# A hybrid decoder layer on eight cores: gate products move from GpSimd to VectorE, and four pieces of work change their place

## The chip, the cores and the metric

One Trainium2 chip, eight cores. Each core runs the same program on its own batch element and none of them talks to another. The metric is the device time in microseconds of the slowest core, as the median of several executions. Engines are called by the names of the profile: PE (TensorE), DVE (VectorE), ACT (ScalarE), POOL (GpSimd), SP (SyncE).

## The reference

One decoder layer for x of 2048 tokens by 1024 channels per core, cut to what matters here:

```python
h = rms_norm(x, norm_mix)                       # "n1"
q_a, k_a, v_a, q_r, f_r, i_r, g_r = split(h @ w_in)
A = rms_norm(sliding_window_attention(rotary(q_a), rotary(k_a), v_a, sinks))   # 8 heads, window 128
f = lb + (1 - lb) * sigmoid(f_r)                # gated recurrence, 4 heads of 128, chunks of 64
key = 1 - f; b = cumsum(log f) in each chunk; qf = silu(q_r)
scores(t, s) = sum_d qf[t] exp(b[t]) * key[s] exp(-b[s])      # s <= t
state = exp(b_last) * state + (key * exp(b_last - b))^T @ i_r
R = rms_norm(scores @ i_r + qf exp(b) @ state) * silu(g_r)
x = x + concat(A, R) @ w_out
x = x + cross_attention(rms_norm(x), rms_norm(mem)) # "n2"; 256 memory tokens, 4 heads
x = x + swiglu(rms_norm(x))                     # "n3", 2816 hidden
y = rms_norm(x)                                 # "fin"
```

## The kernel before

The residual x is held transposed in on-chip memory, in four token groups of 512 (`M.X[0..3]`). The first stage (norm, projections, window attention, recurrence) runs in eight **halves** `hi = 0..7`, two per token group. A half takes two of the sixteen recurrence items `a = 2*hi`, `b = 2*hi+1` (an item is one head of one group) through their projections and gates, finishes the two items of the half before (`c`, `d`), and does two blocks of 128 queries of window attention, `n0` and `n1`. Behind the halves stand the cross attention (16 items, `x_scores`, `x_fill`) and three thirds of the feed-forward block, which are nearly pure matmul.

Each engine has its own program in program order, written out by hand (`half(hi)` in each of `pe_program`, `act_program`, `dve_program`, `pool_program`); there is no scheduler. Semaphores tie them, kept by two helpers: `Tally` counts an engine's ticks, `Buf.take` waits until a buffer's last user gave it back. So an engine that waits holds everything behind it in its own program.

Each half has ten **slots** on PE for work that fills its waits: `slots(hi)` says what stands in them. `hv` is a value projection of the recurrence (`hg("v", i)`, L453, 32 matmuls of 128 columns, evicted by ACT); `wout` an output projection (L494, added to x by DVE, L1396); `kv` the projection of the memory (only half 2, two weight units each); `xa` the product of the cross attention's query weights with the keys (only half 7: "score weights", L544, evicted by ACT L1120 and by DVE L1318 in turn); `k`, `v`, `qr`, `q0` to `q3` the window attention's projections for the next group. All of these and the gate projections take their PSUM bank from a rotation of three (`Plan.dense`): the bank of a product is that of the product three turns back, and PE waits until that one is evicted.

For each item the gates are made so: ACT makes the key (`TH`), silu of q (`SQ`) and log f (`LG`); DVE scans `LG` (L1452); ACT makes `EN` = exp(-b) (L1045) and `LG` = exp(b) (L1046, `hg_exp`); then `hg_gate` on POOL makes `KT` = TH*EN (L1708) and `QT` = SQ*LG (L1713). POOL also issues every weight DMA (L1701, `load`), into a ring of six slots. A load waits until its slot's last user on PE is through. In a half POOL issues up to ten of the half's units, then makes the gates of `a`, issues four more, makes the gates of `b`, and issues the rest.

In the window attention ACT takes exp of the scores (`E`, L1068, two buffers), DVE masks them (`PT`, L1461), PE multiplies with V (L704) and with ones (L712), ACT turns the sum into `DEN`, DVE multiplies (`AT`, L1471, which frees the bank of the next block's product). `half_norm` on DVE scales x by its norm into `H` (L1300), for halves 1, 2, 4 and 7, in pairs between the masks (in half 1 in one go).

At the program's start the DVE makes the rotary angles (`tables(0, 0..7)`, L1344 to L1366, on the positions that SP loads), then scales x into `H` (`scaled("n1", 0, ...)`), then rotates k and qr (`rope`, L1374 to L1382). ACT, in its order, makes the norm's root (`NR`, L943 and L946), then sine and cosine (`sin_tables`, L1002 and L1003, which wait for the last step of the angles), then copies the projection k out (L993), v, and so on. PE projects k, v, then `swap`s k (L482, which waits for ACT's copy of k), then projects qr (into the bank of k, which `rope("k")` gives back), q0 to q3. POOL issues the first weight when x's chunk 6 has landed.

## Time and profile before

| | |
|---|---|
| median of 3 executions | 1005.34 us (1003.9 to 1005.96) |
| the profiled execution | 1001.46 us, span of its slowest core 1000.3 us |
| spans of the eight cores | 996.4 to 1000.3 us |
| mean granted PE clock of the cores | 0.983 to 0.990 |
| busy shares of the slowest core | PE 93%, DVE 49%, ACT 43%, POOL 20% |
| the eight halves | from 41 us to about 349 us of the span |

In all views a time is microseconds from the span's start. "idle before" is an engine's idle time ahead of an instruction, and "<-" names what ended it. The granted clock (PEclk) is in shares of 2.4 GHz, so 0.50 is 1.2 GHz. When an instruction waits for several things, the profile names the one that came last by its records.

### The profile page before, as it was taken

The page shows a single profiled execution, that of the slowest core. Times are in us where ns is not written, and L with a number is a line of the kernel's source. Part 1 is how long each engine was busy: PE and PEld are TensorE (multiplying, and loading weights), DVE is VectorE, ACT ScalarE, POOL GpSimd, SP SyncE. Part 2 cuts the span into 40 slices and gives each one's busy share as a digit, 9 for nine tenths or more (in the row PEclk, how much of TensorE's full clock was granted, in tenths as well). Part 3 has the DMA queues.
Part 4 walks back from the last instruction along what each step waited for, and adds up shares of the span by engine and source line. Part 5 has one row for each costly group of instructions (what it writes and reads, how often), then busy time and mean ns, then how long its engine had stood idle before and what let it go on. Part 6 is the DMA issues. An engine that isn't in the chain of part 4 may idle for free.

```text
span 1000.3 us, 17171 instructions; the slowest of 8 cores (996.4 to 1000.3 us)
## 1 busy us (share of the span) xinstructions
PE 931.4 (93%) x5180; PEld 454.9 (45%) x5270; DVE 485.8 (49%) x840; ACT 428.0 (43%) x767; POOL 196.7 (20%) x343
## 2 busy tenths in 40 slices
PE   3888989999999689899999999999999999999996
PEld 0444555455455244344444444444444444444444
DVE  4258677597575764456465211343112343221377
ACT  4478867977777546455543111000111000111343
POOL 4055353453443441100012100000000000000000
PEclk9988999999999899999999999999999999999998
DMA  7993478544552584300028322221222321000026
GB/s 148 180 212 111 84 125 237 105 68 115 112 80 60 105 138 75 53 1 1 1 42 127 63 43 34 39 38 28 43 36 30 50 37 28 1 1 1 1 108 230
DMA packets 41559, 74.89 MB, mean 75 GB/s; under 512 B 3968, under 2 KB 9856, under 8 KB 41344
## 3 DMA queue, kind: packets, MB, share of 16 engines
q0 software_dynamic: 25488, 45.82, 29.4%
q1 hardware_dynamic: 15984, 27.96, 8.7%
q8 instruction: 49, 0.80, 0.3%
q14 instruction: 38, 0.31, 0.1%
HBM read 109.48 MB, written 9.44 MB: 119 GB/s over the span
## 4 chain that ended last, share of the span: by engine, by line
PE 83%; DVE 5%; issue 5%; ACT 4%; DMA 2%; SPq 1%; POOL 0%; DVEq 0%; ACTq 0%; POOLq 0%
PE PS L913 30%; PE PS L494 15%; PE PS L440 11%; PE PS L796 6%; PE PS L582 5%; PE PS L883 4%; PE PS L453 3%; PE PS L416 2%; DVE X L1680 1%; DVE H L1300 1%; DVE PT L1461 1%; DMA T<-pos 1%; PE PS L704 1%; DMA W<-wu 1%; PE PS L527 1%
## 5 line engine op out<-in xcount | busy, mean ns | idle before, releaser
L913 PE MATMUL PS<-HTF,W 128*128 128x512 bf16 x1379 | 303.2, 379 | 2.2 <-DVE HTF L1300 0.7
L913 PEld LDWEIGHTS PS<-HTF,W 128*128 128x128 bf16 x1408 | 137.7, 98 | 167.2 <-issue 1.4
L1265 ACT ACTIVATE GS<-PS 128x512 f32<-128x512 f32 x88 | 52.5, 597 | 345.6 <-PE PS L913 345.5
L1701 POOL DMA_DIRECT2D W<-wu x174 | 93.2, 546 | 528.8 <-PE PS L913 188.1
L1653 DVE TENSOR_TENSOR HID<-PS,GS 128x512 bf16<-128x512 f32 x88 | 60.9, 692 | 232.7 <-PE PS L913 232.2
L440 PE MATMUL PS<-H,W 128*128 128x512 bf16 x554 | 136.5, 386 | 11.2 <-DVE H L1300 7.8
L1387 DVE TENSOR_TENSOR X<-PS,X 128x512 f32<-128x512 f32 x96 | 66.3, 691 | 95.4 <-PE PS L494 58.4
L494 PE MATMUL PS<-HID,W 128*128 128x512 bf16 x471 | 103.5, 379 | 0.5
L440 PEld LDWEIGHTS PS<-H,W 128*128 128x128 bf16 x576 | 53.9, 98 | 73.7 <-issue 19.8
L494 PEld LDWEIGHTS PS<-HID,W 128*128 128x128 bf16 x480 | 47.0, 98 | 56.6
L1723 POOL TENSOR_SCALAR SGB<-ST,LG 128x128 bf16<-128x128 f32 x112 | 46.3, 413 | 83.8 <-DVE ST L1423 70.4
L796 PE MATMUL PS<-H,W 128*128 128x512 bf16 x252 | 59.6, 386 | 2.6 <-DVE H L1300 2.3
L582 PE MATMUL PS<-XO,W 128*128 128x512 bf16 x251 | 58.9, 379 | 1.1 <-DVE XO L1619 0.9
L953 ACT ACTIVATE NQ<-X 128x512 bf16<-128x512 f32 x96 | 55.1, 619 | 6.0 <-DMA X<-xT 2.6
L1300 DVE SCALAR_TENSOR_TENSOR H<-X,PRM,NR 128x512 bf16<-128x512 f32 x64 | 52.5, 867 | 3.8 <-ACT NR L946 3.8
L883 PE MATMUL PS<-HID,W 128*128 128x512 bf16 (+1 forms) x276 | 50.2, 336 | 0.8 <-DVE X L1671 0.5
L1461 DVE TENSOR_TENSOR PT<-E,CB 128x512 bf16<-128x512 bf16 x62 | 39.1, 658 | 12.8 <-ACT E L1068 11.7
L796 PEld LDWEIGHTS PS<-H,W 128*128 128x128 bf16 x256 | 25.3, 99 | 34.6 <-issue 6.1
L453 PE MATMUL PS<-W,H 128*128 128x128 bf16 x640 | 40.6, 226 | 0.0
L453 PEld LDWEIGHTS PS<-W,H 128*128 128x128 bf16 x640 | 38.9, 102 | 2.7 <-issue 1.3
L582 PEld LDWEIGHTS PS<-XO,W 128*128 128x128 bf16 x256 | 25.0, 98 | 31.4 <-issue 1.6
L416 PE MATMUL PS<-NQ,CB 128*128 128x512 bf16 x95 | 28.0, 396 | 11.3 <-DMA CB<-cst 9.3
(137 smaller groups left out, 1040.2 us busy)
## 6 DMA issues: line engine op xcount, KB each, us to landing
W<-wu POOLq DMA_DIRECT2D x158, 256.0 KB, 5.7
X<-xT SPq DMA_DIRECT2D x12, 1024.0 KB, 12.6
yT<-X SPq DMA_DIRECT2D x6, 1024.0 KB, 4.3
...
```

The lines of the kernel that those rows point to most:

```text
L440: mm = pe.matmul(M.PS[pb][:, :], lhsT=w[:, c * 128:(c + 1) * 128], rhs=h[:, c, :], start=c == 0, stop=c == 7)
L453: mm = pe.matmul(M.PS[pb][:, tt * 128:(tt + 1) * 128], lhsT=h[:, c, tt * 128:(tt + 1) * 128], rhs=w[:, c * 128:(c + 1) * 128], start=c == ...
L494: mm = pe.matmul(M.PS[pb][:, :], lhsT=w[:, c * 128:(c + 1) * 128], rhs=src(c), start=c == 0, stop=c == nk - 1)
L582: mm = pe.matmul(M.PS[pb][:, :], lhsT=M.W[:, BSLOT[c], m * 128:(m + 1) * 128], rhs=M.XO[g % 2][:, c, :], start=c == 0, stop=c == 7)
L796: mm = pe.matmul(M.PS[pb][:, :], lhsT=M.W[:, ASLOT[c], a0:a0 + 128], rhs=M.H1[g % 2][:, c, :], start=c == 0, stop=c == 7)
L883: mm = pe.matmul(M.PS[pb][:, 0:n], lhsT=w[:, c * 128:(c + 1) * 128], rhs=M.HID[:, c, g * G + t0:g * G + t0 + n], start=c == 0, stop=c == l ...
L913: mm = pe.matmul(M.PS[pb][:, :], lhsT=w[:, c * 128:(c + 1) * 128], rhs=M.HTF[g][:, c, :], start=c == 0, stop=c == 7)
L953: act.activation(out=M.NQ[b][:, 0:ncol], in_=src, func=AF.Square).then_inc(*T["act_sq"].tick((tag, g, c)))
L1300: dve.scalar_tensor_tensor(out=dst[:, c, 0:ncol], in0=src[:, c, 0:ncol], scalar=M.PRM[:, col:col + 1], in1=M.NR[:, 0:ncol], op0=ALU.mult, ...
L1387: dve.tensor_tensor(out=M.X[g][:, m, :], in0=M.PS[pb][:, :], in1=M.X[g][:, m, :], op=ALU.add).then_inc(*T["dve_x"].tick(key))
L1653: dve.tensor_tensor(out=M.HID[:, jj, g * G:(g + 1) * G], in0=M.PS[pa + 1][:, :], in1=M.GS[pair % 2][:, :], op=ALU.mult).then_inc(*T["dve_m ...
L1701: pool.dma_start(out=dst, in_=M.wu[unit_of(key), :, 0:n]).then_inc(*T["w%d" % s].tick())
```

## The change

Five edits:

1. **Gate products on VectorE.** `hg_gate` moves from POOL to DVE: 32 `tensor_tensor` of 128x512 (two per item). The gates of `a` stand behind the mask of (n0, 1), those of `b` behind the mask of (n1, 0).
2. **Weight issue free of gates.** POOL issues a half's units from the ninth on in one row.
3. **Score products in pairs of banks.** In half 7 the four `xa` of four banks each become eight of two banks each, and a slot may hold two pieces of work; ACT's and DVE's evictions are split likewise.
4. **Value projections.** In half 0 the two `hv` move from slots 1 and 5 to slots 4 and 7, behind the score matmuls (L686) of n0 and behind those of (n1, 1).
5. **x scaled ahead of tables.** At the start DVE makes four of the eight steps of the angles, scales x, and makes the other four. POOL's first weight waits for x's chunk 5 and no longer for chunk 6.

```diff
     if hi == 7:
-        xa, wo = [("xa", h) for h in range(4)], [("wout", 2, m) for m in range(4)]
-        return [v[0], xa[0], wo[0], v[1], xa[1], wo[1], xa[2], wo[2], xa[3], wo[3]]
+        xa, wo = [("xa", p) for p in range(8)], [("wout", 2, m) for m in range(4)]
+        return [v[0], xa[0], [wo[0], xa[1]], v[1], xa[2], [wo[1], xa[3]], xa[4], [wo[2], xa[5]], xa[6], [wo[3], xa[7]]]
     if hi == 0:
-        return [None, v[0], None, None, None, v[1], None, None, None, None]
+        return [None, None, None, None, v[0], None, None, v[1], None, None]
...
-    def xa(h):
-
-        if h == 0:
+    def xa(p):
+
+        h, part = divmod(p, 2)
+        if p == 0:
             pe.wait_ge(*T["in_xk"].at(0))
         w = [weight(("xq", 2 * h + k)) for k in range(2)]
-        for b in range(4):
+        for b in (2 * part, 2 * part + 1):
...
+    def hg_gate(i):
+        j, t = i % 2, T["dve_gate"]
+        dve.wait_ge(*T["act_gate"].at(("p", i)))
+        dve.wait_ge(*P.kt[j].take(("kt", i), ("am", i - 2)))
+        dve.tensor_tensor(out=M.KT[j][:, :], in0=M.TH[j][:, :], in1=M.EN[j][:, :], op=ALU.mult).then_inc(*t.tick())
...
+        dve.wait_ge(*P.qt[j].take(("qt", i)))
+        dve.tensor_tensor(out=M.QT[j][:, :], in0=M.SQ[j][:, :], in1=M.LG[j][:, :], op=ALU.mult).then_inc(*t.tick())
...
         swa_mask(n0, 1)
+        hg_gate(a)
         slot(hi, 4)
...
         swa_mask(n1, 0)
+        hg_gate(b)
         if hi != 1:
             half_norm(hi, ALL[2:4])
         swa_att(n0)
...
-    for k in range(8):
+    for k in range(4):
         tables(0, k)
     dve.wait_ge(*P.h1[0].take(("n1", 0)))
     for c in ALL:
         dve.wait_ge(*T["in_x0%d" % c].at(0))
     scaled("n1", 0, ALL, M.X[0], M.H1[0])
+    for k in range(4, 8):
+        tables(0, k)
     rope("k", 0)
...
-        for key in lst[8:10]:
+        for key in lst[8:]:
             load(key)
-        hg_gate(a)
-        for key in lst[10:14]:
-            load(key)
-        hg_gate(b)
-        for key in lst[14:]:
-            load(key)
...
-    pool.wait_ge(*T["in_x06"].at(0))
+    pool.wait_ge(*T["in_x05"].at(0))
```

The order of the instructions shows at three places what moves. In these rows the number behind a name is a buffer's, and line numbers of the changed kernel differ from those of the kernel before. First the DVE at the program's start: angles (CAST, TENSOR_SCALAR, SIN, COS) and the scaling of x into H, before and then changed.

```order
L1350 CAST T_59<-T_60 128x512
L1353 CAST SIN<-T_59 128x512
L1356 TENSOR_TENSOR SIN<-T_60,SIN 128x512
L1357 TENSOR_SCALAR T_60<-T_60 128x512
L1360 CAST T_59<-T_60 128x512
L1363 CAST COS<-T_59 128x512
L1366 TENSOR_TENSOR COS<-T_60,COS 128x512
L1300 SCALAR_TENSOR_TENSOR H_48<-X_43,PRM,NR 128x512 x8
L1374 TENSOR_TENSOR T_59<-PS,COS 128x512
```

```order
L1360 CAST T_59<-T_60 128x512
L1363 CAST SIN<-T_59 128x512
L1310 SCALAR_TENSOR_TENSOR H_48<-X_43,PRM,NR 128x512 x8
L1366 TENSOR_TENSOR SIN<-T_60,SIN 128x512
L1367 TENSOR_SCALAR T_60<-T_60 128x512
L1370 CAST T_59<-T_60 128x512
L1373 CAST COS<-T_59 128x512
L1376 TENSOR_TENSOR COS<-T_60,COS 128x512
L1384 TENSOR_TENSOR T_59<-PS,COS 128x512
```

The eight scalings now stand ahead of the last five instructions of the angles; the first instruction of the rotation of k still stands behind both.

Then POOL in half 2, where the slots hold the eight `kv` of two units each: from the states' carries (SGC) to the first state of the next half (SGB), before and then changed.

```order
L1731 TENSOR_SCALAR SGC_101<-SC_95,EB 128x128
L1731 TENSOR_SCALAR SGC_102<-SC_96,EB 128x128
L1701 DMA W<-wu 128x1024 x2
L1708 TENSOR_TENSOR KT_85<-TH_69,EN_75 128x512
L1713 TENSOR_TENSOR QT_83<-SQ_71,LG_73 128x512
L1701 DMA W<-wu 128x1024 x4
L1708 TENSOR_TENSOR KT_86<-TH_70,EN_76 128x512
L1713 TENSOR_TENSOR QT_84<-SQ_72,LG_74 128x512
L1701 DMA W<-wu 128x1024 x8
L1723 TENSOR_SCALAR SGB_97<-ST_89,LG_73 128x128
```

```order
L1745 TENSOR_SCALAR SGC_101<-SC_95,EB 128x128
L1745 TENSOR_SCALAR SGC_102<-SC_96,EB 128x128
L1728 DMA W<-wu 128x1024 x14
L1737 TENSOR_SCALAR SGB_97<-ST_89,LG_73 128x128
```

The four gate products are gone, and all fourteen loads (eight of this half, six of the next) stand in one row.

Last the DVE in half 7, from the mask of (n0, 1) to the scaling behind the mask of (n1, 0), before and then changed. CAST W<-PS is an eviction of score weights, X_45<-PS the addition of an output projection, H_48 the scaling of x.

```order
L1461 TENSOR_TENSOR PT_64<-E_66,CB 128x512
L1318 CAST W<-PS 128x2x256 x2
L1300 SCALAR_TENSOR_TENSOR H_48<-X_43,PRM,NR 128x512 x2
L1396 TENSOR_TENSOR X_45<-PS,X_45 128x512
L1461 TENSOR_TENSOR PT_61<-E_65,CB 128x512
L1461 TENSOR_TENSOR PT_62<-E_66,CB 128x512
L1300 SCALAR_TENSOR_TENSOR H_48<-X_43,PRM,NR 128x512 x2
```

```order
L1484 TENSOR_TENSOR PT_64<-E_66,CB 128x512
L1463 TENSOR_TENSOR KT_85<-TH_69,EN_75 128x512
L1468 TENSOR_TENSOR QT_83<-SQ_71,LG_73 128x512
L1328 CAST W<-PS 128x2x256
L1310 SCALAR_TENSOR_TENSOR H_48<-X_43,PRM,NR 128x512 x2
L1406 TENSOR_TENSOR X_45<-PS,X_45 128x512
L1328 CAST W<-PS 128x2x256
L1484 TENSOR_TENSOR PT_61<-E_65,CB 128x512
L1484 TENSOR_TENSOR PT_62<-E_66,CB 128x512
L1463 TENSOR_TENSOR KT_86<-TH_70,EN_76 128x512
L1468 TENSOR_TENSOR QT_84<-SQ_72,LG_74 128x512
L1310 SCALAR_TENSOR_TENSOR H_48<-X_43,PRM,NR 128x512 x2
```

Each pair of gate products stands ahead of an eviction or a scaling that stood there before, and one of the two evictions has moved behind the addition.

## Rows read from the trace of the kernel before

Columns of a window: from:to and length, then for each engine busy time (instructions), then PEclk, share of the DMA engines, GB/s.

**Rows 1.** Windows by stage: half 0, 1, 2, 3-6, 7, rest.

```profile
41.00:58.90 17.90, 12.40 (x103) 6.94 (x102) 7.07 (x9) 13.43 (x26) 7.88 (x9) 0.90 1.06 214
58.90:102.80 43.90, 39.63 (x278) 21.32 (x282) 31.72 (x57) 36.54 (x66) 20.11 (x31) 0.88 0.66 149
102.80:148.90 46.10, 41.50 (x350) 26.94 (x354) 33.68 (x61) 36.32 (x71) 22.86 (x37) 1.00 0.61 99
148.90:298.30 149.40, 142.74 (x1091) 75.84 (x1108) 108.47 (x216) 115.45 (x215) 65.44 (x111) 1.00 0.55 119
298.30:349.40 51.10, 40.63 (x302) 22.63 (x306) 34.25 (x59) 35.24 (x66) 18.02 (x31) 0.93 0.44 85
349.40:1000.30 650.90, 630.74 (x2962) 291.31 (x3017) 255.07 (x407) 174.60 (x299) 49.36 (x97) 0.99 0.26 48
```

**Rows 2.** DVE and POOL groups, 26 to 365 us: count, busy, mean ns of one.

```profile
L1461 DVE TENSOR_TENSOR PT<-E,CB 128x512 bf16<-128x512 bf16 x62 | 39.1, 658 | 12.8 <-ACT E L1068 11.7 <-issue 0.4 <-PE PS L712 0.3
L1300 DVE SCALAR_TENSOR_TENSOR H<-X,PRM,NR 128x512 bf16<-128x512 f32 x32 | 30.2, 989 | 2.3 <-ACT NR L946 2.3
L1445 DVE TENSOR_TENSOR REC<-SG,RO 128x512 bf16<-128x512 f32 x14 | 9.2, 682 | 0.0
L1713 POOL TENSOR_TENSOR QT<-SQ,LG 128x512 bf16<-128x512 f32 x16 | 22.9, 1431 | 0.0
```

**Rows 3.** Scalings of half 7, then masks of half 4: min, median, max ns.

```profile
L1300 DVE SCALAR_TENSOR_TENSOR H<-X,PRM,NR x7: 735/741/4423, 328.3 to 348.7; 128x512 bf16<-128x512 f32 x7
L1461 DVE TENSOR_TENSOR PT<-E,CB x5: 408/411/1434, 211.7 to 219.9; 128x512 bf16<-128x512 bf16 x5
```

**Rows 4.** Instructions in order of time at the start.

```profile
16.75 0.63 ACT L946 ACTIVATE NR<-NR 128x512 f32<-128x512 f32 x1
20.38 5.39 DVE L1300 SCALAR_TENSOR_TENSOR H<-X,PRM,NR 128x512 bf16<-128x512 f32 x8
20.41 1.28 ACT L1002 ACT_TABLE_LOAD   x1 [3.03 <-DVE COS L1366]
26.29 2.84 PE L453 MATMUL PS<-W,H 128*128 128x128 bf16 x32
26.59 0.58 ACT L993 CAST KA<-PS 128x512 bf16<-128x512 f32 x1 [3.64 <-PE PS L440]
28.97 0.38 PE L482 MATMUL PS<-KA,CB 128*128 128x512 bf16 x1
29.41 3.40 PE L440 MATMUL PS<-H,W 128*128 128x512 bf16 x15
```

**Rows 5.** Instructions in order of time, end of half 0 and start of half 1.

```profile
56.18 1.53 PE L704 MATMUL PS<-PT,VA 128*64 128x512 bf16 x4 [2.84 <-DVE AT L1471]
58.89 3.19 PE L440 MATMUL PS<-H,W 128*128 128x512 bf16 x7 [0.33 <-issue]
```

**Rows 6.** The window behind that wait.

```profile
56.10:62.00 5.90, 5.49 (x17) 2.18 (x19) 1.54 (x3) 2.81 (x7) 3.42 (x7) 0.50 1.03 218
```

**Rows 7.** PE's waits, 26 to 365 us: us in total, times, longest.

```profile
PE PS L704 <- DVE PT L1461: 2.0, 3, 0.8
```

**Rows 8.** Half 2 in order of time.

```profile
134.02 2.18 POOL L1701 DMA_DIRECT2D W<-wu  x4
139.82 2.18 PE L527 MATMUL PS<-MN,W 128*128 128x256 bf16 x16 [2.09 <-DMA W<-wu]
```

**Rows 9.** PE's waits in half 2.

```profile
PE PS L527 <- DMA W<-wu: 3.6, 2, 2.1
```

**Rows 10.** The weight loads of 129 to 149 us, from issue to landing.

```profile
DMA to landing us min/median/max: 5.6/7.9/9.2
```

**Rows 11.** PE's waits in half 7.

```profile
PE PS L544 <- ACT W L1120: 5.0, 4, 1.6
PE PS L544 <- DVE X L1396: 3.1, 1, 3.1
```

**Rows 12.** Half 7 in order of time: the exps of (n0, 1).

```profile
325.31 1.07 ACT L1068 ACTIVATE E<-PS 128x512 bf16<-128x512 f32 x2
```

More of the change, by code:

```diff
@@ L260, in slots, with works @@
     return v + q[0:3] + [None] + q[3:7]
+def works(hi, s):
+    work = slots(hi)[s]
+    return work if isinstance(work, list) else [work] if work else []
 def ring_units(hi):
     lst = []
-    for work in slots(hi):
-        if work and work[0] in ("kv", "xa"):
-            lst += [({"kv": "kv", "xa": "xq"}[work[0]], 2 * work[1] + k) for k in range(2)]
-        elif work and work[0] != "hv":
-            lst.append(work)
+    for s in range(10):
+        for work in works(hi, s):
+            if work[0] == "kv":
+                lst += [("kv", 2 * work[1] + k) for k in range(2)]
+            elif work[0] == "xa":
+                lst += [("xq", work[1] + k) for k in range(2 if work[1] % 2 == 0 else 0)]
+            elif work[0] != "hv":
+                lst.append(work)
     return lst
@@ L323, in __init__ @@
             "dve_h", "dve_x", "dve_rope", "dve_ang", "dve_mask", "dve_mix", "dve_scan", "dve_state", "dve_copy", "dve_set",
-            "pool_gate", "pool_state", "pool_sq",
+            "dve_gate", "pool_state", "pool_sq",
         ):
@@ L547, in xa @@
             PS[pb].fill(("xa", h, b), T["pe_proj"])
-        for k in range(2):
-            done(("xq", 2 * h + k))
-        if h == 3:
+        if part == 1:
+            for k in range(2):
+                done(("xq", 2 * h + k))
+        if p == 7:
             P.w[4].back("xk", T["pe_proj"])
@@ L1110, in kv_copy, with xa_copy @@
             copy_out(M.KV[:, 2 * p:2 * p + 2, :].rearrange("p a b -> p (a b)"), ("kv", p))
-    def xa_copy(h):
-        for b in (0, 2):
-            s = ASLOT[2 * b]
-            if h == 0:
-                for k in range(2):
-                    act.wait_ge(*P.w[s + k].take("a", held(s + k)))
-            pb = P.bank["xa", h, b]
-            act.wait_ge(*PS[pb].full(("xa", h, b)))
-            act.copy(out=M.W[:, s:s + 2, h * MEM:(h + 1) * MEM], in_=M.PS[pb][:, :].rearrange("p (a b) -> p a b", a=2)).then_inc(*T["act_copy"].tick(("xa", h, b)))
-            PS[pb].back(("xa", h, b), T["act_copy"])
+    def xa_copy(p):
+        h, b = p // 2, 2 * (p % 2)
+        s = ASLOT[2 * b]
+        if h == 0:
+            for k in range(2):
+                act.wait_ge(*P.w[s + k].take("a", held(s + k)))
+        pb = P.bank["xa", h, b]
+        act.wait_ge(*PS[pb].full(("xa", h, b)))
+        act.copy(out=M.W[:, s:s + 2, h * MEM:(h + 1) * MEM], in_=M.PS[pb][:, :].rearrange("p (a b) -> p a b", a=2)).then_inc(*T["act_copy"].tick(("xa", h, b)))
+        PS[pb].back(("xa", h, b), T["act_copy"])
     def xb_copy(h):
```

101 lines of the change are left out of this document (47 added, 54 removed).

## Prediction

> **What bounds the kernel now.** I began with busy time by stage [rows 1]. Behind half 7 PE is busy for 630.74 of 650.9 us, and no edit touches that part, so nothing is to be had there. The start and the eight halves take the first 349.4 us. In the halves PE idles for 17.90 - 12.40 = 5.5 us (half 0), 4.3 (half 1), 4.6 (half 2), 6.7 (halves 3 to 6 together) and 10.5 us (half 7). That is 31.6 us, and all that can be won, but for the clock: in halves 0, 1 and 7 the granted clock is 0.90, 0.88 and 0.93, where it is 1.00 in halves 2 to 6. Next I read what ends the idle times [rows 7, 9, 11]: in half 7 evictions by ACT (5.0 us) and a DVE addition (3.1 us in one wait), in half 2 weights (3.6 us), and 2.0 us of masks in all halves.
>
> Then why these are late. A scaling takes 741 ns in the middle and 4423 at worst; the worst stands at 328.3, beside POOL's gate products. A mask takes 411 or 1434 ns [rows 3]. The means over the halves are 989 and 658 ns [rows 2]. So a POOL product of 1431 ns stops those DVE instructions that read two on-chip tensors. The Trainium skill (SBUF — State Buffer, "SBUF: two separate sides") says that such a DVE instruction and a POOL instruction take one shared port pair, whole, in turn; by the 4423 ns the trace agrees.
>
> **The change part by part.** The sums are made against the profiled execution, 1001.46 us, which is 0.39% under the median of 1005.34.
>
> Gates on DVE. Nearest row: REC, the same shape and types, 682 ns [rows 2]. 32 x 0.682 = 21.8 us of DVE. What goes: 62 masks cost 39.1 us; at the 411 ns of an undisturbed one 25.5, so 13.6 less. 32 scalings cost 30.2 us; at 5.39 / 8 = 0.67 [rows 4] 21.6, so 8.6 less. DVE as a whole stays level (21.8 - 13.6 - 8.6 = -0.4 us), but PE waits for a mask or an addition and no longer for one that stands behind two POOL products. Bounds: the gate at 0.41 (the mask's row) gives 13 us, at 1.43 (POOL's) 46 us; I take 0.68. The gates wait for nothing new: exp(b) stands ahead of the exps whose masks DVE has just made.
>
> Start: **+3.0 us**. NR is ready at 16.75 + 0.63 = 17.4 [rows 4], and DVE has done four steps of the angles by then, so scaling starts at 17.45, not at 20.38: 2.9 us sooner. PE follows at DVE's pace and is through with k and v 2.9 us sooner, near 26.2 for 29.1. But sine and cosine are wanted by an ACT that copies k only after them. The second four steps (17.45 to 20.33 before) now end at 17.45 + 5.39 + 2.9 = 25.8; table load 1.28 and two functions bring 28.4, and the copy of k 29.0 (was 27.2). The swap cannot be sooner than it was (28.97), and qr waits for the bank that the rotation of k gives back, 29.0 + 0.07 + 0.7 = 29.85, where it began at 29.41: 0.45 us later. Between 26.2 and 29.85 PE has one matmul. After an idle time of 2.84 us in half 0 PE was granted 0.50 for the 5.9 us behind it [rows 5, 6]; after 2.09 us in half 2 it kept 1.00 [rows 8, 1]. 3.65 us is beyond both, so I expect 0.50 for some 5 us of full load, which costs half, 2.55 us. Bounds: 0.45 (no fall) to 3.5 (a fall of 6 us). The earlier first weight is covered; it only lets PE start at 18.2, and its use ends in the same wait.
>
> Half 0: **-3.1**. Before, the masks and AT of the last block stood beside POOL's four products; PE idled 2.84 us for AT [rows 5] and then ran at 0.50 [rows 6]. Now the masks cost 0.41, the gates of `a` fall into DVE's wait for exps, and the second value projection stands in PE's wait. Two masks that are 0.7 to 1.0 cheaper each, less the 1.4 us of the gates of `b` ahead of AT, which POOL's neighbourhood no longer stretches, leave about half of the 2.84: 1.4 us. The seven matmuls of 3.19 us are then at 3.40 / 15 = 0.227 each [rows 4, 5], 1.6 for 3.19, and with the wait of 0.33 shortened a little 1.7. If the clock falls here anyway, or the gates eat the masks' gain, the 3.1 is nothing.
>
> Half 1: **-0.8**. Memory squares on POOL still stand beside the first masks. The masks of (n0, 1) end 1.9 us sooner, and PE's wait of 0.8 ends [rows 7]; the gates of `a` (1.4) take the rest of it.
>
> Half 2: **-3.7**. POOL's four loads at 134.02 stood straight behind the gates of `a`, two products of 1.43 us [rows 2, 8], and PE waited for the first of them until 139.82, 5.8 us behind its issue, the shortest landing being 5.6 [rows 10]. Without the products alone they go out 2.9 us sooner, more than the 2.09 us of the wait, and sooner yet where the slots are free before. The other wait (3.6 - 2.1 = 1.5, [rows 9]) hangs on the loads behind the gates of `b` and goes in the same way. AT, behind the gates of `b`, comes into view with 0.3 us; masks and additions give 0.4: 3.6 + 0.4 - 0.3 = 3.7. Bounds: 0 (landings of 9.2) to 4.6, the whole idle time.
>
> Halves 3 to 6: **-1.0**. Half of the 6.7 us is not masks. Halves 3 and 5 win 0.7 each; 0.7 is the 2.0 us of mask waits [rows 7] less half 1's 0.8, over two, and a little for the eviction chain. In half 4 DVE also has additions and scalings; two gates of 0.68 ahead of AT are one more than the cheaper masks pay for, and I put PE's share at 0.4, a loss. Half 6 is level. Bounds: -3 to +2.
>
> Half 7: **-6.8**. PE's waits of 5.0 and 3.1 us are four evictions asked of a rotation of three banks, and an addition behind a scaling of 4.4 us [rows 11, 3]. In pairs of banks PE has other work between. What is left is DVE in a row. From the first mask of (n0, 1) to the last addition it has 6 masks x 0.41 = 2.5, 8 scalings x 0.67 = 5.4, and 15 of about 0.68 (4 gates, 5 evictions, 3 additions, 2 AT, 1 REC) = 10.2: 18.1 us without a gap. It starts when the first exp ends, 325.9 before [rows 12] and some 1.4 sooner now, 324.5. So the last addition, which frees the bank of the next half's first product, is done at 342.6, and that product began at 349.4. PE's own waits stay under 2 us, so the clock holds. Bounds: -4.0 (no earlier start, 0.1 more for each instruction) to -8.5 (PE's idle less 2).
>
> Sum: +3.0 - 3.1 - 0.8 - 3.7 - 1.0 - 6.8 = **-12.4 us**, 989.1 of 1001.46; from the median **993.0 us**.
>
> **The rivals.** (B) The start costs only its 0.45 us since the clock holds on the slowest core: -15, 990.5. For it: the swap breaks the idle time in two, and 2.09 us kept 1.00. Against: 3.65 us is longer than the 2.84 that did not. Chance 0.12.
>
> (C) The pair is shared whoever holds it, and DVE becomes what POOL was. DVE is 49% busy on the whole but 34.25 of 51.1 us in half 7 [rows 1]. If the gates stand ahead of what PE waits for, halves 0, 1 and 3 to 6 win nothing and half 7 half: +3.0 - 3.7 - 3.4 = -4, 1001. For it: evictions and additions do stand behind gates. The Trainium skill (Perfetto Trace Analysis) warns that shifting work between GpSimd and DVE might not help because they share a read port. Chance 0.2.
>
> (D) Weights are late for another reason: landing of 7.9 us in the middle means a queue, and the earlier issue only lengthens it. Then half 2 wins nothing: -8.7, 996.6. Against: 139.82 is 5.8 us behind the issue, no more than the shortest landing, so there was no queue then. Chance 0.1.
>
> (E) Slower: gates on PE's path in every half. Each gate that PE pays in full costs 0.68; what is won without them is 3.7 + 6.8 - 3.0 = 7.5 us, so from 11 of the 32 on the change loses, and at 16 it costs +3.4: 1008.8. Chance 0.05.
>
> Forecast 0.53. Its own range is 989 to 998.
>
> **How the numbers follow.** 0.2% of 1005 is 2.0 us, about what a measurement of this kernel can tell from no change. Forecast, B and D are faster in full (0.75); C at -4 mostly (0.17 of 0.2, 0.02 same, 0.01 slower); E slower in 0.04 of 0.05. Faster 0.92, same 0.03, slower 0.05. The range takes in B, D and most of C: 988.0 to 1001.0.
>
> **What would show it.** In the changed profile: masks at about 0.41 us and scalings at 0.74, but for half 1's first masks; gates at 0.68; the copy of k at 28.4, qr's first matmul near 29.9 and then 0.43 us each; no fall of the clock at 55 us; no wait for weights in half 2; half 7 about 6 us shorter and DVE without a gap in its second part. It is wrong if the clock falls in half 0 or in half 7 all the same, or if PE waits for AT (L1471's successor) in every half.

## The result and the profile after

The changed kernel takes 994.2 us (median of 4, 992.29 to 995.24), the kernel before 1005.34 us beside it (median of 3): a ratio of 0.989, 95% interval 0.9867 to 0.9912. The forecast was 993.0 us, range 988.0 to 1001.0. The profiled execution of after took 994.1 us, 7.4 less than that of before. Some executions fall in a slow state of the chip (here one of the kernel before, 1094.07 us), and the medians and ratios in this text leave them out.

The slowest core is now core 5. The same six stages as in [rows 1], each window beginning with the first gate projection of its half (half 0's is set as long behind the swap of qr as before's). The columns are those of [rows 1].

```profile
44.10:62.06 17.96, 14.52 (x103) 8.26 (x100) 7.65 (x13) 13.45 (x25) 1.78 (x4) 0.82 1.03 203
62.06:104.64 42.58, 38.16 (x289) 20.46 (x288) 31.04 (x61) 37.28 (x69) 14.02 (x25) 0.96 0.66 151
104.64:145.97 41.33, 40.54 (x348) 26.50 (x347) 29.87 (x63) 35.27 (x69) 17.15 (x33) 1.00 0.65 98
145.97:293.45 147.48, 144.71 (x1110) 76.25 (x1108) 110.34 (x234) 114.75 (x215) 43.87 (x96) 1.00 0.60 124
293.45:338.58 45.13, 39.05 (x310) 22.26 (x307) 31.89 (x65) 35.12 (x66) 12.72 (x28) 1.00 0.35 66
338.58:993.10 654.52, 637.27 (x3018) 292.67 (x3018) 254.31 (x406) 174.59 (x299) 49.17 (x97) 0.99 0.26 49
```

Half 7 went from 51.10 to 45.13 us and its clock from 0.93 to 1.00. Half 2 lost nearly all of PE's idle time: 41.33 - 40.54 = 0.8 us where it was 4.6. Half 0 kept its length, and there the two parts of the time have changed places: PE's idle time went from 5.5 to 3.4 us, and its busy time rose from 12.40 to 14.52 at a clock that fell from 0.90 to 0.82. Part of that is a border: before, the stretch at the low level (1.2 GHz, 0.50) lay behind the wait at 56.18, on both sides of half 0's end at 58.9; now it lies within half 0, and half 1's clock is 0.96 for 0.88. The table of marks further down does not depend on this border.

The groups that answer to [rows 2], columns as there, 26 to 357 us:

```profile
L1484 DVE TENSOR_TENSOR PT<-E,CB 128x512 bf16<-128x512 bf16 x62 | 26.2, 450 | 10.1 <-ACT E L1078 9.1 <-PE PS L722 0.3
L1310 DVE SCALAR_TENSOR_TENSOR H<-X,PRM,NR 128x512 bf16<-128x512 f32 x32 | 22.4, 747 | 2.3 <-ACT NR L956 2.3
L1468 DVE TENSOR_TENSOR QT<-SQ,LG 128x512 bf16<-128x512 f32 x16 | 11.0, 686 | 0.0
```

Masks fell from 658 to 450 ns, scalings from 989 to 747, and a gate on DVE takes 686 ns (QT's; KT's takes 685) where one on POOL took 1431. The gates add 22.0 us to DVE, and masks and scalings give back 12.9 + 7.8 = 20.7. In half 7 the worst scaling is now no longer than the median one (min, median, max ns), where it was 4423 [rows 3]:

```profile
L1310 DVE SCALAR_TENSOR_TENSOR H<-X,PRM,NR x8: 743/747/748, 322.7 to 337.1; 128x512 bf16<-128x512 f32 x8
```

Some of PE's waits over the start and the halves, 26 to 357 us (us in total, times, longest):

```profile
PE PS L696 <- ACT E L1078: 3.7, 4, 1.5
PE PS L490 <- ACT KA L1003: 3.1, 1, 3.1
PE PS L448 <- DVE X L1406: 1.9, 1, 1.9
PE PS L553 <- DVE W L1328: 1.3, 2, 0.9
PE PS L535 <- DMA W<-wu: 0.2, 1, 0.2
```

The waits for evictions by ACT in half 7 (5.0 us, [rows 11]) are gone, the waits for weights in half 2 are 0.2 us for 3.6 [rows 9], and there is a new one of 3.1 us ahead of the swap of k, with a copy by ACT at its end. That is the start of the program. Its instructions in order of time (start, duration, engine, line):

```profile
17.50 5.39 DVE L1310 SCALAR_TENSOR_TENSOR H<-X,PRM,NR 128x512 bf16<-128x512 f32 x8 [0.31 <-ACT NR L956]
23.42 2.59 PE L461 MATMUL PS<-W,H 128*128 128x128 bf16 x32
25.77 1.28 ACT L1012 ACT_TABLE_LOAD   x1 [8.38 <-DVE COS L1376]
28.21 0.56 ACT L1003 CAST KA<-PS 128x512 bf16<-128x512 f32 x1
29.06 0.58 PE L490 MATMUL PS<-KA,CB 128*128 128x512 bf16 x1 [3.05 <-ACT KA L1003]
29.71 6.20 PE L448 MATMUL PS<-H,W 128*128 128x512 bf16 x16
```

Scaling starts 2.9 us sooner, the projections k and v are over at 26.0, and then PE stands still until ACT, which waited 8.38 us for the cosine's angle, has loaded its table, made both functions and copied k. The sixteen matmuls behind the swap take 6.20 us; before, fifteen took 3.40 [rows 4].

Where the clock falls at different times on different cores, one core is a poor witness. This table is worked out from the timelines of all eight cores, as means. "qr" is the time of qr's swap. The other columns run from one mark to the next: a mark is the first transposed product of a half's first finished item (L624), some 1.8 us into the half, the last mark the first scores behind the halves. The figures are good to about 0.1 us.

| us, mean of 8 cores | qr | half 0 | 1 | 2 | 3 | 4 | 5 | 6 | 7 and 10 us behind it | end mark |
|---|---|---|---|---|---|---|---|---|---|---|
| before | 32.0 | 28.6 | 46.0 | 42.3 | 37.9 | 38.2 | 37.7 | 35.5 | 61.4 | 359.5 |
| after | 34.7 | 27.8 | 45.0 | 39.3 | 37.0 | 38.1 | 36.8 | 35.6 | 55.7 | 350.0 |
| difference | +2.7 | -0.8 | -1.0 | -3.0 | -0.9 | -0.1 | -0.9 | +0.1 | -5.7 | -9.5 |

What is behind the end mark is the same in both. In two columns the cores of one kernel differ. In half 0 the cores of the kernel before read 27.8 to 27.9 or 29.2, with the same waits. In the last but one column those of the changed kernel read 55.1 to 55.6 or 56.5 to 56.8. In half 0 it is the clock; in the other it was not looked into. The other columns are steadier. The experiments below are read by the same marks. Line numbers differ a little from kernel to kernel; the names in a row tell what it is. Each ratio is to the kernel before, timed beside the experiment. That kernel's median was 1003.75 us beside start_old, clock_kept, sin_early and hv_old, 1004.67 beside loads_h2, gates_only, pairs_only and fours, and 1005.60 beside sin_add, filled and gates_short, so it is the ratios that are compared.

### The profile page after: what moved, and what is told of

Its sections match the earlier page's. It is cut to its first block, busy times and chain, and to the rows that moved or that the text cites. A ratio compares the mean times of both kernels' runs of the same rounds, so it can differ in the third digit from the quotient of the medians.

```text
span 993.1 us, 17269 instructions; the slowest of 8 cores (985.5 to 993.1 us)
## 1 busy us (share of the span) xinstructions
PE 940.0 (95%) x5270; PEld 456.9 (46%) x5270; DVE 480.4 (48%) x872; ACT 426.8 (43%) x767; POOL 153.3 (15%) x311
## 4 chain that ended last, share of the span: by engine, by line
PE 86%; DVE 5%; issue 3%; ACT 2%; DMA 1%; SPq 0%; DVEq 0%; ACTq 0%; POOL 0%; POOLq 0%
PE PS L923 30%; PE PS L502 15%; PE PS L448 12%; PE PS L806 6%; PE PS L592 5%; PE PS L893 4%; PE PS L461 3%; PE PS L424 2%; DVE H L1310 1%; PE PS L696 1%; DVE X L1707 1%; DMA X<-xT 1%; PE PS L714 1%; PE PS L535 1%; PE PS L722 1%
## 5 line engine op out<-in xcount | busy, mean ns | idle before, releaser
L448 PE MATMUL PS<-H,W 128*128 128x512 bf16 x576 | 141.3, 391 | 9.8 <-DVE H L1310 6.6
L502 PEld LDWEIGHTS PS<-HID,W 128*128 128x128 bf16 x480 | 47.0, 98 | 56.6
L806 PE MATMUL PS<-H,W 128*128 128x512 bf16 x256 | 60.1, 386 | 2.6 <-DVE H L1310 2.6
L963 ACT ACTIVATE NQ<-X 128x512 bf16<-128x512 f32 x96 | 55.1, 620 | 6.5 <-DMA X<-xT 3.9
L1310 DVE SCALAR_TENSOR_TENSOR H<-X,PRM,NR 128x512 bf16<-128x512 f32 x64 | 44.7, 747 | 4.1 <-ACT NR L956 4.1
L893 PEld LDWEIGHTS PS<-HID,W 128*128 128x128 bf16 x280 | 27.0, 98 | 23.0 <-issue 1.2
```

The costliest lines, as they stand in the source:

```text
L448: mm = pe.matmul(M.PS[pb][:, :], lhsT=w[:, c * 128:(c + 1) * 128], rhs=h[:, c, :], start=c == 0, stop=c == 7)
L502: mm = pe.matmul(M.PS[pb][:, :], lhsT=w[:, c * 128:(c + 1) * 128], rhs=src(c), start=c == 0, stop=c == nk - 1)
L806: mm = pe.matmul(M.PS[pb][:, :], lhsT=M.W[:, ASLOT[c], a0:a0 + 128], rhs=M.H1[g % 2][:, c, :], start=c == 0, stop=c == 7)
L893: mm = pe.matmul(M.PS[pb][:, 0:n], lhsT=w[:, c * 128:(c + 1) * 128], rhs=M.HID[:, c, g * G + t0:g * G + t0 + n], start=c == 0, stop=c == l ...
L963: act.activation(out=M.NQ[b][:, 0:ncol], in_=src, func=AF.Square).then_inc(*T["act_sq"].tick((tag, g, c)))
L1310: dve.scalar_tensor_tensor(out=dst[:, c, 0:ncol], in0=src[:, c, 0:ncol], scalar=M.PRM[:, col:col + 1], in1=M.NR[:, 0:ncol], op0=ALU.mult, ...
```

## Experiments

**The start, three ways.** The first puts the start back as it was.

```diff
-    for k in range(4):
+    for k in range(8):
         tables(0, k)
...
     scaled("n1", 0, ALL, M.X[0], M.H1[0])
-    for k in range(4, 8):
-        tables(0, k)
...
-    pool.wait_ge(*T["in_x05"].at(0))
+    pool.wait_ge(*T["in_x06"].at(0))
```

> The changed kernel with the start of the kernel before: all eight steps of the angles, then the scaling of x, and POOL's first weight behind chunk 6. Theory (the new start costs about 3 us, 0.5 to 1 of it a later qr and the rest the halved clock behind PE's wait for the copy of k): 991.2 us against 994.2 of the changed kernel, a ratio to the kernel before of 0.986, swap of qr back at 31.4 to 32.6, and qr's matmuls 0.23 us apart. Rival (the start is hidden behind later waits of half 0, which give it back): 994.2, 0.989, with half 1 beginning as late as now.

Measured: 990.43 us, ratio 0.9867 (0.9852 to 0.9882). qr at 32.5, the end mark at 346.9, 3.1 us sooner than with the new start. So "x scaled ahead of tables" loses: 0.989 - 0.9867 = 0.0023 by the ratios, which is 2.3 us, and 3.1 by the marks. The two intervals of the ratios overlap, so the loss rests on the marks: 2.2 us of it stand at qr's swap already, on which the steps below bear, and the other 0.9 is spread over halves 0, 2 and 7. No half gives the delay back.

The second leaves the new start and gives PE something to do while it waits.

```diff
         if x == "v":
+            for r in range(8):
+                pe.matmul(M.PS[6][:, :], lhsT=ONES, rhs=M.H1[0][:, r, :], start=True, stop=True)
             swap("k", 0)
```

> The changed kernel with eight more matmuls of 512 columns on PE between the projection v and the swap of k, into a bank that nobody reads at that time: work added in the wait, 1.8 us at full clock. They feed nothing. Theory (what makes qr slow is the clock, and the clock falls since PE stands still): the wait before the swap shrinks from 2.0 to 3.1 us to about 1, qr and q0 run at 0.23 us a matmul on every core, 991.7 us, 0.9865. Rival (the clock falls because of the slow projection k, whatever stands behind it): qr still at 0.43 on most cores, 994.2 to 994.7, 0.989.

Measured: 991.36 us, ratio 0.9875 (0.986 to 0.989), and two kinds of cores. On five of the eight the swap of qr comes at 32.3 to 32.9, on three (0, 2 and 5) at 34.1 to 35.0. Two of them, PE in order of time from the projection k on; first core 1:

```profile
18.26 5.12 PE L448 MATMUL PS<-H,W 128*128 128x512 bf16 x8 [3.07 <-DVE H L1312]
23.17 3.62 PE L461 MATMUL PS<-W,H 128*128 128x128 bf16 x32
26.58 2.21 PE L837 MATMUL PS<-H,CB 128*128 128x512 bf16 x8
28.78 0.38 PE L490 MATMUL PS<-KA,CB 128*128 128x512 bf16 x1
29.46 3.61 PE L448 MATMUL PS<-H,W 128*128 128x512 bf16 x16 [0.31 <-DVE T L1386]
```

and core 5 of the same execution:

```profile
23.50 1.95 PE L461 MATMUL PS<-W,H 128*128 128x128 bf16 x32
25.28 1.89 PE L837 MATMUL PS<-H,CB 128*128 128x512 bf16 x8
29.15 0.38 PE L490 MATMUL PS<-KA,CB 128*128 128x512 bf16 x1 [1.98 <-ACT KA L1005]
29.84 5.30 PE L448 MATMUL PS<-H,W 128*128 128x512 bf16 x16 [0.31 <-DVE T L1386]
```

On core 1 the projection v ran at 3.62 us for 32 matmuls, the low level, already: the slow projection k (eight matmuls spread over 5.12 us) had let the clock fall. Then PE never stood still, and qr had full clock. On core 5 v ran at full clock (1.95), the eight added matmuls were over at 27.2, a wait of 1.98 us remained, and the clock fell behind it. On the other four of the five good cores a wait of 1.16 to 1.39 us remained, and the clock held; on the three bad ones it was 1.98 to 2.11. The work added was too little on three cores. So the theory held on five cores and missed on three, and the rival is half right as well: the slow projection k does let the clock fall, but then it is back in time. What costs is the low level that falls on qr.

How the 2.7 us divide is read from the time between the swap of k and that of qr. In the kernel before it is 3.67 us on all eight cores. In clock_kept it is 4.13 or 4.14 on the five cores with the clock kept and 5.54 to 5.82 on the other three. In the changed kernel it is 4.11 on core 4, which kept its clock, and 5.72 in the mean. So the low level costs 5.72 - 4.11 = 1.6 us, the wait for the bank that the rotation of k gives back 0.4, and the swap of k itself comes 0.7 later in the mean (29.0 for 28.35).

The third mends the start. Five steps of the angles go ahead of the scaling, and ACT makes the sine when it can, copies k, and only then waits for the cosine.

```diff
-    for k in range(4):
+    for k in range(5):
         tables(0, k)
...
-        act.wait_ge(*T["dve_ang"].at(("cos", g)))
+        act.wait_ge(*T["dve_ang"].at((0, 4) if g == 0 else ("cos", g)))
         act.activation(out=M.SIN[:, :], in_=M.SIN[:, :], func=AF.Sin, scale=M.PRM[:, 57:58]).then_inc(*T["act_sin"].tick())
+        if g == 0:
+            qc_copy("k", 0)
+            act.wait_ge(*T["dve_ang"].at(("cos", g)))
```

> The changed kernel with five steps of the angles ahead of the scaling in place of four, and ACT makes the sine as soon as the fifth is done, then copies k, and only then waits for the last step and makes the cosine. Theory (the new start loses because ACT holds the copy of k behind both functions and a table load): table load and sine lie beside the scaling, cosine at 26.4, the swap of k right behind v, qr near 27.5 where it was 29.7 (29.4 before the change), no halved clock: 5 us faster than the changed kernel, 989 us, 0.984. Rival (half 0 waits for the rotated k and qr or its weights, which come no sooner): at most 3 us, 991 to 992, 0.986.

Measured: 988.89 us (lowest 987.58), ratio 0.9856 (0.9836 to 0.9876). qr at 29.9 in the mean, 4.8 us sooner than in the changed kernel, the end mark at 344.4, 5.6 sooner. By the ratios the gain is 0.989 - 0.9856, 3.4 us, less than the marks and less than the 5 expected, and the two intervals just overlap. The start now, core 5:

```profile
17.06 1.28 ACT L1012 ACT_TABLE_LOAD   x1 [0.72 <-DVE SIN L1369]
24.39 0.63 ACT L1016 ACTIVATE COS<-COS 128x512 f32<-128x512 f32 x1 [0.58 <-DVE COS L1379]
24.77 0.38 PE L490 MATMUL PS<-KA,CB 128*128 128x512 bf16 x1
26.03 3.61 PE L448 MATMUL PS<-H,W 128*128 128x512 bf16 x16 [0.88 <-DVE T L1387]
```

The table load lies beside the scaling, the swap stands right behind v, the wait is 0.88 us, and sixteen matmuls take 3.61. Against start_old qr's swap is 2.6 us sooner (29.9 for 32.5), so scaling early pays only with ACT's order changed too.

**Half 0.** First the two value projections back in slots 1 and 5.

```diff
     if hi == 0:
-        return [None, None, None, None, v[0], None, None, v[1], None, None]
+        return [None, v[0], None, None, None, v[1], None, None, None, None]
```

> The changed kernel with the two value projections of half 0 in slots 1 and 5 again. Theory (they fill PE's waits for exps and masks in half 0 better where they stand now): about 1 us slower than the changed kernel, 995.2 us, 0.990, with PE's wait for AT, now nothing, at 1 us or more. Rival (the idle time of half 0 only changes its place, and the clock falls in it either way): 994.2, 0.989.

Measured: 994.12 us, ratio 0.9901 (0.9886 to 0.9916). Half 0 takes 28.5 us for 27.8, and the wait for AT is back (2.65 us on the core shown, 2.6 to 2.84 on all), as in [rows 5]:

```profile
58.35 1.21 PE L714 MATMUL PS<-PT,VA 128*64 128x512 bf16 x4 [2.65 <-DVE AT L1494]
```

The 1 us is not shown: the marks have 0.7, no more than two kernels with the same half 0 differ by (below), and the intervals of the ratios overlap. What is shown is the wait. AT is late although the masks cost 0.4 us here, and gates_only, with cheap masks too, waits 2.6 to 2.84 us for it on its eight cores, where the kernel before has 2.84. So it was the place of the second value projection that took the wait away, not cheaper masks.

Why does half 0 win so little, with 2.1 us less idle time? In the changed kernel PE does this (core 5):

```profile
52.05 0.86 PE L696 MATMUL PS<-QA,KA 64*128 64x512 bf16 x2 [1.49 <-ACT E L1078]
53.81 0.71 PE L714 MATMUL PS<-PT,VA 128*64 128x512 bf16 x2 [0.90 <-DVE PT L1484]
55.68 1.07 PE L696 MATMUL PS<-QA,KA 64*128 64x512 bf16 x2 [0.94 <-ACT E L1078]
56.68 3.60 PE L461 MATMUL PS<-W,H 128*128 128x128 bf16 x32
```

No wait is over 1.5 us, and yet the second value projection takes 3.60 us where the first took 1.96: the low level. It is 3.6 us on all eight cores. The window of 53.8 to 61.0 us was granted 0.62:

```profile
53.80:61.00 7.20, 6.25 (x42) 4.23 (x44) 4.86 (x10) 5.45 (x13) 0.00 (x0) 0.62 1.06 214
```

To see whether the waits do it, the next kernel fills them. It stands on the best kernel so far, which is sin_early with one more edit, told first:

```diff
+        if hi == 7:
+            slot(hi, 9)
         if hi != 1:
             half_norm(hi, ALL[6:8])
-        slot(hi, 9)
+        if hi < 7:
+            slot(hi, 9)
```

> sin_early with one more edit: in half 7 DVE makes the eviction and addition of slot 9 ahead of the last two scalings, not behind them. Theory (behind half 7 PE waits 1.9 us for the bank of the addition, and 1.4 us of that are the two scalings of x): 1.4 us faster than sin_early, 988.0 us for 989.4 or a ratio of 0.984, and the norm's last scalings are still in time for the scores behind the halves. Rival (PE then waits for what DVE or ACT has next): level with sin_early, 0.9856.

Measured: 988.65 us, ratio 0.9831 (0.9815 to 0.9847), the first whose interval lies clear of the changed kernel's. PE's wait for the addition behind half 7 is 0.60 us for 1.93.

Half 7 with what is behind it takes 54.2 us where it took 55.6 in sin_early, 1.4 less, as expected; the ratio agrees in sign, and its interval overlaps that of sin_early. Now the filling:

```diff
         slot(hi, 4)
+        if hi == 0:
+            filler(5)
         swa_sc(n1, 0)
         slot(hi, 5)
         slot_swap(hi, 4)
+        if hi == 0:
+            filler(3)
         swa_av(n0)
+        if hi == 0:
+            filler(3)
```

> sin_add with eleven more matmuls of 512 columns in half 0, put into three waits of PE for exps and masks (5, 3 and 3, into a bank that nobody reads; they feed nothing): 2.5 us of work at full clock in 3.5 us of waits. Theory (the second value projection of half 0 takes 3.1 to 3.6 us for 1.96 since PE's short waits let the clock fall): 1.95 us for it on most cores, half 0 about 1 us shorter than in sin_add. Rival (the clock does not hang on these waits, or the filling delays the scores): half 0 0 to 1 us longer.

Measured: 987.9 us, ratio 0.9826 (0.9809 to 0.9843). The second value projection takes 1.96 us on every one of the eight cores. The window of 16 us around it, with a clock of 1.00 in filled (core 1):

```profile
40.00:56.00 16.00, 14.56 (x112) 7.62 (x111) 7.65 (x13) 13.80 (x29) 0.42 (x1) 1.00 1.06 211
```

and of 0.89 in sin_add (core 0):

```profile
41.00:57.00 16.00, 12.44 (x98) 7.46 (x98) 7.65 (x13) 13.42 (x28) 0.00 (x0) 0.89 1.03 217
```

So the waits, short as they are, make the clock fall, and half 0 (from qr's swap to the mark) is 26.2 us for 27.4. That is the 1 us expected; but half 1 takes 46.6 for 45.4 and gives it back, and in the ratio filled and sin_add are level. PE's idle time in half 1 shows where it goes: 3.6 us in the mean of the cores in sin_add, 4.7 in filled. The added waits are for ACT's squares of x (0.7 us for 0.2), for DVE's scaled x (2.6 for 2.3) and for the rotation (0.7 for 0.6). PE arrives earlier, and x and its norm do not. No experiment made them earlier.

**Half 2: the weights, or DVE?** In the kernel before, POOL issues the six units in question ahead of the gates of `a`, in half 2 only.

```diff
-        for key in lst[8:10]:
+        cut = (8, 14, 14) if hi == 2 else (8, 10, 14)
+        for key in lst[8:cut[1]]:
             load(key)
         hg_gate(a)
-        for key in lst[10:14]:
+        for key in lst[cut[1]:14]:
             load(key)
```

> The kernel before with one edit: in half 2 POOL issues units 11 to 14 ahead of the gates of a and not between a and b. Gates stay on POOL. Theory (half 2's gain is that of weights that stood behind gates): PE's 3.6 us of waits for weights go, half 2 is 2.5 to 3 us shorter (POOL's gates of a come later, by up to the wait for a slot), a ratio of 0.9973. Rival (half 2's gain came from DVE free of POOL's products): 1.000, the weights earlier and PE waiting for something else in their place.

Measured: 1001.4 us, ratio 0.9965 (0.9953 to 0.9978). Half 2 is 40.3 us for 42.3. On four cores its longest wait is this, on the other four one of 0.9 us for a mask:

```profile
PE PS L704 <- DVE AT L1471: 0.8, 1, 0.8
```

No wait for a weight is left on any core, so what these weights stood behind were the gates. Of the 3.0 us that half 2 won, 2.0 are theirs, and that is what PE waited for weights in the kernel before in the mean of the cores, 2.1 us: from nothing on core 1 to 3.6 on core 0. The other microsecond has the size of the wait for AT or a mask (0.8 or 0.9) that comes into view while the gates stay on POOL; gates_only has no such wait in half 2.

**Gates and pairs apart.** Three kernels: before with the gates on DVE (and the loads in one row) alone, before with the pairs of banks alone, and after without the pairs. The pairs are these lines and the eviction of two banks at a time that goes with them; fours is the changed kernel with them turned back:

```diff
-        xa, wo = [("xa", p) for p in range(8)], [("wout", 2, m) for m in range(4)]
-        return [v[0], xa[0], [wo[0], xa[1]], v[1], xa[2], [wo[1], xa[3]], xa[4], [wo[2], xa[5]], xa[6], [wo[3], xa[7]]]
+        xa, wo = [[("xa", 2 * h), ("xa", 2 * h + 1)] for h in range(4)], [("wout", 2, m) for m in range(4)]
+        return [v[0], xa[0], wo[0], v[1], xa[1], wo[1], xa[2], wo[2], xa[3], wo[3]]
```

> The kernel before with the gates on DVE and, since nothing stands between them any more, the weight issue in one row: no other edit. Theory (these two edits carry most of the gain of halves 1 to 6 and over half of half 7's): half 0 0 to -1, half 1 -1, half 2 -3, halves 3 to 6 -2.5, half 7 -3.5, together -10 us, a ratio of 0.990. Rival (gates on DVE are level as the sum of DVE's time is, and the other edits bring the gain): -3 us for the weights alone, 0.997.

> The kernel before with one edit: the score products of half 7 in pairs of banks (gates on POOL, old start, old value projections). Theory (half 7's gain has two parts, and the 4.4 us scaling beside POOL's gates stays): PE's 5.0 us of waits for evictions by ACT fall to about 2, the 3.1 us wait for the addition stays, -2.5 us, a ratio of 0.9975, half 7 at 48.5 us for 51. Rival (the pairs carry nothing while POOL holds DVE up): 1.000.

> The changed kernel with the score products in fours again: each slot of half 7 holds all four banks of a head, and ACT and DVE evict in that order. Theory (pairs are worth some 2.5 us of half 7): 996.7 us where the changed kernel has 994.2, or a ratio of 0.9915 for 0.989, half 7 at 47.5 for 45 us, with 4 to 5 us of waits for evictions. Rival (gates off POOL brought all of half 7's gain): 0.989.

| | ratio, 95% | half 0 | 1 | 2 | 3 | 4 | 5 | 7 and 10 us behind it |
|---|---|---|---|---|---|---|---|---|
| before | 1 | 28.6 | 46.0 | 42.3 | 37.9 | 38.2 | 37.7 | 61.4 |
| gates_only | 0.993 (0.9907 to 0.9953) | 29.0 | 45.0 | 39.0 | 37.0 | 38.1 | 36.8 | 60.2 |
| pairs_only | 0.9999 (0.9987 to 1.001) | 29.5 | 46.0 | 42.2 | 37.9 | 38.2 | 37.7 | 60.8 |
| fours | 0.9922 (0.9909 to 0.9935) | 28.0 | 45.0 | 39.1 | 37.0 | 38.1 | 36.8 | 59.9 |
| after | 0.989 (0.9867 to 0.9912) | 27.8 | 45.0 | 39.3 | 37.0 | 38.1 | 36.8 | 55.7 |

pairs_only and before have the same half 0, and it reads 29.5 and 28.6: about 1 us is what the clock's timing does to a single half 0. The second value projection ran at the low level or partly so (3.1 to 3.6 us) on four cores of pairs_only and on none of before. Halves 1 to 6 are settled: gates and loads alone bring all of it, 1.0 + 3.3 + 0.9 + 0.1 + 0.9 = 6.2 us. In halves 1, 3 and 5 it is the gates, not the loads: before has no wait for a weight there, and what goes are PE's waits for masks, 0.9, 0.6 and 0.7 us in the mean.

Half 7 is the surprise. Gates alone win 1.2 us there, pairs alone 0.6, both together 5.7. (Within each of these kernels the cores differ by 1.3 to 2.1 us in this column, so the two small numbers are uncertain by some tenths; 5.7 is not in doubt.) Neither theory said so: with 2.5 us for the pairs and 3.5 for the gates I had added up two parts. The waits of PE from 290 us on show why; gates_only first (a wait for an eviction by ACT, L1130, and by DVE, L1328):

```profile
PE PS L553 <- ACT W L1130: 6.1, 4, 2.7
PE PS L502 <- DVE W L1328: 1.7, 4, 1.0
```

DVE is fast, but four banks are asked of a rotation of three at once, and PE waits for evictions as in [rows 11]; its wait for the addition is gone, and others stand in its place. In pairs_only the rotation has room, but DVE is held up:

```profile
330.46 1.28 POOL L1718 TENSOR_TENSOR KT<-TH,EN 128x512 bf16<-128x512 f32 x1
330.47 3.79 DVE L1471 TENSOR_TENSOR PT<-E,CB 128x512 bf16<-128x512 bf16 x1 [0.30 <-PE PS L722]
336.97 0.60 PE L553 MATMUL PS<-W 128*128 128x256 bf16 x4 [2.06 <-ACT W L1130]
340.01 1.01 PE L553 MATMUL PS<-W 128*128 128x256 bf16 x4 [2.44 <-DVE W L1328]
```

One mask of 0.41 us takes 3.79 beside POOL's two gate products, and the evictions behind it are late. POOL issues two weights behind the products (332.90 to 334.02), and the mask ends only at 334.26. It is the same pair of causes in series: each alone leaves the other to end the wait.

**The price of a gate on DVE.** The changed kernel with an eighth of each product. Seven eighths of the gate products are left out; KT and QT are set to zero once at the start.

```diff
-        dve.tensor_tensor(out=M.KT[j][:, :], in0=M.TH[j][:, :], in1=M.EN[j][:, :], op=ALU.mult).then_inc(*t.tick())
+        dve.tensor_tensor(out=M.KT[j][:, 0:64], in0=M.TH[j][:, 0:64], in1=M.EN[j][:, 0:64], op=ALU.mult).then_inc(*t.tick())
```

> The changed kernel with each gate product made of its first 64 columns only (the rest of KT and QT keeps old values, set to zero at the start), so that a gate costs DVE some 0.1 to 0.2 us and not 0.69. This leaves out seven eighths of the gate products. Theory (PE pays for few of the 32 gates, 15 us of DVE vanish from its idle time): 1 to 2 us faster than the changed kernel, 992.5 to 993, 0.9875. Rival (DVE is what POOL was, and gates stand on PE's path in every half): 5 to 10 us faster, 0.98.

Measured: 993.24 us, ratio 0.988 (0.9865 to 0.9896). A gate now takes 219 ns for 686, so 15 us of DVE's work are gone. By the ratio that is worth 1.0 us, but the intervals overlap. In halves 1 to 6 no column differs from after by more than 0.3 us. In half 7 the gates do cost PE something, though the mean of the cores hides it (55.8 for 55.7): PE's idle time is 4.9 us for 5.9, since its waits for evictions by DVE are 0.3 us for 1.3,

```profile
PE PS L553 <- DVE W L1328: 0.3, 1, 0.3
```

and the cores at the shorter of the two levels read 54.3 for 55.1, those at the longer one 56.0 for 56.6. Seven of eight cores are at the longer one here, three in after. qr's swap, ahead of every gate, is at 35.5 for 34.7. That fits the lower end of the theory: all 32 gates together cost PE about 1 us, and the waits that show it are those of half 7.

## Why the prediction was right, and where it missed

The total was near: 994.2 us for 993.0. By steps, with the mean over the cores as the measure:

| step | predicted | measured | |
|---|---|---|---|
| start | +3.0 | +2.7 | mechanism right; its parts miss by +0.7 and -0.9 |
| half 0 | -3.1 | -0.8 | **failed** |
| half 1 | -0.8 | -1.0 | right |
| half 2 | -3.7 | -3.0 | mechanism right, 0.7 too much: the wait of the worst core |
| halves 3 to 6 | -1.0 | -1.8 | 3 and 5 right, 4 taken as a loss that did not come |
| half 7 | -6.8 | -5.7 | mechanism right, 1.1 too much |
| sum | -12.4 | -9.5 | |

The mean over cores is not the metric: by the ratio the kernel won 1.1% of 1005.34, 11.1 us (8.8 to 13.4), and both sums lie within that. That the total came out within 1.2 us is in part luck: by the marks the steps promised 2.9 us too much, and the profiled execution was to take 989.1 and took 994.1.

**Start.** The copy of k came at 28.21 (predicted 28.4), the first matmul of qr at 29.71 (29.9), and its sixteen took 6.20 us (0.43 us each predicted, 0.39 measured). Between core 0 before and core 5 after, the two that were profiled as slowest, all of it fits: 0.4 us for the bank and 2.6 for the clock. In the mean of the cores the clock cost 1.6, not 2.55, and the swap of k came 0.7 later, which the prediction put at nothing ("The swap cannot be sooner than it was (28.97)"). Core 0, at 28.97, was the latest of the eight; the mean was 28.35. The two misses cancel. The prediction read the fall of the clock from the length of one wait (3.65 against 2.84 and 2.09 us). The runs show less order. In the changed kernel cores 4 and 1 waited the same 2.02 us, behind the same 3.62 us of the projection v; core 4 had full clock for qr:

```profile
29.03 0.38 PE L490 MATMUL PS<-KA,CB 128*128 128x512 bf16 x1 [2.02 <-ACT KA L1003]
29.69 3.61 PE L448 MATMUL PS<-H,W 128*128 128x512 bf16 x16 [0.28 <-DVE T L1384]
```

and core 1 had not: the same sixteen matmuls took 5.30 us. Nor had core 5 of clock_kept behind 1.98 us. So the length of the wait alone does not decide.

**Half 0.** The step that failed is the clock: "The seven matmuls of 3.19 us are then at 3.40 / 15 = 0.227 each", and "no fall of the clock at 55 us". Behind it stood the reading that one long wait makes the clock fall, and that the long wait goes. The wait of 2.84 us went. But three waits of 1.49, 0.90 and 0.94 us did the same, and the second value projection paid 1.64 us (3.60 - 1.96) on all cores. filled shows it from the other side: with the waits filled, all eight cores ran it in 1.96. The prediction had named this ("If the clock falls here anyway, or the gates eat the masks' gain, the 3.1 is nothing") and put no chance of its own on it; and its own sign of being wrong, that the clock falls in half 0 all the same, came true. The term was also read from one core. Behind the same wait of 2.84 us the first eight matmuls of the projection took 2.15 us on core 1 of the kernel before and 3.59 on core 2 (one row of each):

```profile
57.61 2.15 PE L440 MATMUL PS<-H,W 128*128 128x512 bf16 x8
57.41 3.59 PE L440 MATMUL PS<-H,W 128*128 128x512 bf16 x8
```

Four cores are like either, so even a clock that held would have given back the 1.6 us on half of the cores only, and some 0.3 on the others (at full clock eight take 1.89). The other part, 1.4 us of idle time, was there and more (5.5 to 3.4). It came from the place of the value projections, as the wait for AT in hv_old and gates_only shows, and the prediction took its size from cheaper masks.

**Halves 1, 3 and 5** are as predicted, and gates_only shows them with no other edit. In half 4 the gate ahead of AT was to cost 0.4 us; it cost nothing: PE's idle time there is 0.4 us in before, after and gates_short alike.

**Half 2.** loads_h2 shows the mechanism: the two waits for weights were loads behind gates. Rival D (a queue, and nothing won) is dead. The mis-sized term is the 3.6 us of waits: that was core 0, the worst, and the mean was 2.1, of which loads_h2 brings 2.0. The waits for weights did not all go either: 0.2 us stayed on core 5, 0.5 in the mean.

**Half 7.** The row of 18.1 us on DVE was the right way to see it. Measured, from the first mask of (n0, 1) at 320.03 to the end of the last addition at 338.44, it is 18.4 us, though with one gap in it that was not foreseen:

```profile
320.03 0.91 DVE L1484 TENSOR_TENSOR PT<-E,CB 128x512 bf16<-128x512 bf16 x2 [3.19 <-ACT E L1078]
334.62 0.69 DVE L1494 TENSOR_TENSOR AT<-PS,DEN 128x512 f32<-128x512 f32 x1 [1.76 <-ACT DEN L1090]
337.75 0.69 DVE L1406 TENSOR_TENSOR X<-PS,X 128x512 f32<-128x512 f32 x1
```

The addition was to be done 342.6 - 298.3 = 44.3 us into the half and was at 338.44 - 293.45 = 45.0. The clock held. Against the mean of the cores the 6.8 was 1.1 too much. What the step did not see is that the two edits work only together; as it summed a row that has both, its number did not suffer.

**The rivals.** B (no clock fall at the start) held on one core of eight; the metric is the slowest. C, that DVE becomes what POOL was, is refuted by gates_short: with gates of 219 ns in place of 686 the kernel wins about 1 us, where the rival had 5 to 10. The Trainium skill (Perfetto Trace Analysis, "Optimizing Scalar/DVE Operations") warns that work shifted between GpSimd and VectorE may not help, since they share a read port. Here it helped: the 32 products held DVE's masks and scalings up by 20.7 us as long as POOL made them, and DVE makes them itself in 22.0. That is the trade: DVE's load is the same, but no mask stands for 3.79 us at a place that PE waits for. E, gates on PE's path in every half, did not come about: by gates_short only half 7 pays. The prediction took the scaling of 4423 ns as agreement with a port that is held in turn. It is more than that gives: the two products that ran beside it took 1.28 and 1.27 us, and with its own 0.74 that makes 3.3. The rest, 1.1 us, is open. Two sums are off by 0.1 to 0.2 us: from the median of 1005.34 the -12.4 makes 992.9 and B's -15 makes 990.3.
